# Suffix sums of the prefix's log gates: two fp32r products of GpSimd-made parts in place of one fp32 product

### What does this kernel compute?

```python
log_a = log_sigmoid(z_g @ w_gla_gate + b_gla_gate) / 16.0     # (L, 4 heads * 64)
G = cumsum(log_a within each 64-frame chunk)
G_tot = G[:, :, -1]
k_dec = k * exp(G_tot[:, :, None] - G)                        # suffix sums of log_a in the exponent
dS = einsum('bnthk,bnthv->nbhkv', k_dec, v)
a_chunk = exp(G_tot)
S = a_chunk * S + dS                                          # scanned over all chunks
o = einsum('bnthk,nbhkv->bnthv', q, S_all)
```

### What was edited?

GpSimd copies the log gates of a prefix tile, carry included, to an fp32r high part, and subtracts that from them for an fp32r low part. TensorE multiplies both parts by an fp32r copy of the triangle into the same bank. GpSimd also makes that copy of the two triangles, once. The two own tiles keep the fp32 product. To make room in SBUF, the scrap output of the squares loses its own bf16 buffer and goes in fp32 to the buffers of the output gate and of the scores, `kv_e` shares a buffer with the keys, and ScalarE's evacuation of the output gate waits for one semaphore more.

```diff
-    rg = [sbuf(f"rg{t}", [P, 512]) for t in range(TILES)]
+    rg_all = sbuf("rg", [P, D])
+    rg = [rg_all[:, 512 * t:512 * t + 512] for t in range(TILES)]
...
+    def squares(after_attention):
+        return s_all[:, 0:D] if after_attention else rg_all[:, :]
...
+    later_parts = sbuf1("later_parts", [P, 2 * P], F32R)
...
-    squares = sbuf1("squares", [P, D], BF16)
...
+    la_hi, la_lo = (sbuf1(n, [P, KEYW], F32R) for n in ("la_hi", "la_lo"))
...
         pool.tensor_copy(gains[:, :], raw[0][:, 512:512 + 3 * KT]).then_inc(gain_ok, 1)
+        pool.wait_ge(cst_in, 16 * CONSTS)
+        pool.tensor_copy(later_parts[:, :], cst[:, HEAD_CST + 2 * P:HEAD_CST + 4 * P]).then_inc(later_ok, 1)
+        for n in range(TILES, NT):
+
+            pool.wait_ge(carry_ok, n - TILES + 1)
+            pool.wait_ge(suf_mm, n)
+            pool.tensor_copy(la_hi[:, :], la[n % 2][:, :]).then_inc(la_hi_ok, 1)
+            pool.wait_ge(la_hi_ok, n - TILES + 1)
+            pool.tensor_tensor(la_lo[:, :], la[n % 2][:, :], la_hi[:, :].bitcast(F32), ALU.subtract).then_inc(la_lo_ok, 1)
...
         def evac_r(t):
             wait_product(act, r_mm, 0, t, TILES - 1, ("R", 3))
+            act.wait_ge(att_sq, 1)
...
             pe.wait_ge(carry_ok, n - TILES + 1)
-            rows, sums = (OLD, later_old) if n == NT - 1 else (slice(0, P), later)
-
-            pe.matmul(SUF[:, 0:KEYW], sums[rows, :], la[i][rows, :], start=True, stop=True).then_inc(suf_mm, 1)
+            pe.wait_ge(la_lo_ok, n - TILES + 1)
+            if n == TILES:
+                pe.wait_ge(later_ok, 1)
+            rows, o = (OLD, P) if n == NT - 1 else (slice(0, P), 0)
+            sums = later_parts[rows, o:o + P]
+            pe.matmul(SUF[:, 0:KEYW], sums, la_hi[rows, :], start=True, stop=False)
+            pe.matmul(SUF[:, 0:KEYW], sums, la_lo[rows, :], start=False, stop=True).then_inc(suf_mm, 1)
```

More of the change, by code:

```diff
@@ L190, in program @@
     raw_t2 = sbuf1("raw_t2", [P, D])
-    kv_e = sbuf1("kv_e", [P, 256])
     q = [m[:, 512:1024] for m in mix]
-    s = [sbuf1(f"s{i}", [P, 4, KEYS]) for i in range(2)]
-    tmp = s[0][:, :, :].rearrange("p h k -> p (h k)")[:, 0:512]
-    tmp_k = s[1][:, :, :].rearrange("p h k -> p (h k)")[:, 0:KV_HEADS * HD]
+    s_all = sbuf1("s", [P, 8 * KEYS])
+    s = [s_all[:, 4 * KEYS * i:4 * KEYS * i + 4 * KEYS].rearrange("p (h k) -> p h k", h=4) for i in range(2)]
+    tmp = s_all[:, 0:512]
+    tmp_k = s_all[:, 4 * KEYS:4 * KEYS + KV_HEADS * HD]
+    def squares(after_attention):
+        return s_all[:, 0:D] if after_attention else rg_all[:, :]
     p_meta = [sbuf1(f"p_meta{i}", [P, 4 * META]) for i in range(2)]
@@ L223, in program @@
     k_n = [sbuf1(f"k_n{i}", [P, KZW]) for i in range(3)]
+    kv_e = k_n[0][:, 0:256]
+    sbuf1("u_gap", [P, 48])
     u = [sbuf1(f"u{i}", [P, KEYW]) for i in range(2)]
@@ L229, in program @@
         q_t = [early.enter_context(nc.sbuf_tensor(f"q_t{t}", [P, 2, 4, CHUNK], F32)) for t in range(TILES)]
+    sbuf1("kd_gap", [P, 16])
     kd_hi = [sbuf1(f"kd_hi{i}", [P, KEYW], F32R) for i in range(2)]
     kd_lo = [sbuf1(f"kd_lo{i}", [P, KEYW], F32R) for i in range(2)]
+    la_hi, la_lo = (sbuf1(n, [P, KEYW], F32R) for n in ("la_hi", "la_lo"))
     first.close()
@@ L314, in program @@
     gate_mm, abs_ok, exp_ok, ln_ok = sem("gate_mm"), sem("abs_ok"), sem("exp_ok"), sem("ln_ok")
-    la_ok = sem("la_ok")
+    la_ok, la_hi_ok, la_lo_ok, later_ok = (sem(n) for n in ("la_ok", "la_hi_ok", "la_lo_ok", "later_ok"))
     suf_mm, dec_ok, carry_ok, kd_ok, kd_hi_ok = (
@@ L607, in prep_squares @@
                 act.wait_ge(att_sq, TILES)
-            act.activation(squares[:, :], raw_t[tok_slot(pi)][:, :], ACT.Square, scale=D ** -0.5,
+            act.activation(squares(pi >= TILES + 2), raw_t[tok_slot(pi)][:, :], ACT.Square, scale=D ** -0.5,
                            accum_out=x_ms[pi % 2]).then_inc(x_sq, 1)
@@ L685, in att_squares @@
                 o = 512 * t + 256 * c
-                e = act.activation(squares[:, o:o + 256], mix_att[t][:, 256 * c:256 * c + 256], ACT.Square,
+                e = act.activation(squares(t)[:, o:o + 256], mix_att[t][:, 256 * c:256 * c + 256], ACT.Square,
                                    accum_out=a_ss[:, 2 * t + c:2 * t + c + 1])
```

### What did one profiled run look like?

How to read it: one execution, slowest core, us unless ns; L and a number is a source line. 1 busy time by engine, 2 the same in 40 slices (tenths; PEclk the granted TensorE clock), 3 DMA queues, 4 the chain that set the end, 5 groups by cost and what they waited for, 6 DMA issues and landing times.

```text
span 400.4 us, 7200 instructions; the slowest of 8 cores (399.0 to 400.4 us)
## 1 busy us (share of the span) xinstructions
PE 386.1 (96%) x2731; PEld 352.1 (88%) x2731; DVE 283.7 (71%) x559; ACT 263.3 (66%) x524; POOL 0.4 (0%) x5
## 2 busy tenths in 40 slices
PE   4899999999999999999999999999999999999994
PEld 3787887798999999999689999999999998888883
DVE  3667975589898999988876885766767657544335
ACT  4787868799988888667555876647474647443314
POOL 0000000000000000000000000000000000000000
PEclk9999999999999999999999999999999999999998
DMA  7999940089857675116935478664747486876002
GB/s 201 313 290 292 336 155 0 5 247 258 225 167 206 170 200 159 52 29 179 304 119 163 113 255 259 202 214 132 232 149 255 121 280 212 246 228 204 6 2 106
DMA packets 21459, 72.93 MB, mean 182 GB/s; under 512 B 2384, under 2 KB 3120, under 8 KB 21424
## 3 DMA queue, kind: packets, MB, share of 16 engines
q1 hardware_dynamic: 21136, 72.07, 59.7%
q10 hardware_dynamic: 288, 0.39, 0.3%
HBM read 71.40 MB, written 1.05 MB: 181 GB/s over the span
## 4 chain that ended last, share of the span: by engine, by line
PE 80%; DMA 8%; DVE 5%; ACT 3%; issue 2%; SPq 1%; ACTq 0%; DVEq 0%
PE bank L1864 10%; PE bank L1866 10%; PE bank L1865 10%; PE bank L1912 5%; PE bank L1911 5%; PE bank L1913 5%; DMA raw_t<-own_tok 4%; PE bank L1446 3%; PE bank L1448 3%; PE bank L1447 3%; PE bank L1637 3%; PE bank L1639 3%; PE bank L1638 3%; DMA raw<-w_in 2%; DMA raw<-w_out 2%; PE bank L1494 2%
## 5 line engine op out<-in xcount | busy, mean ns | idle before, releaser
L970 DVE SCALAR_TENSOR_TENSOR wl<-raw,gains,wh 128x512 fp32r<-128x512 f32 (+1 forms) x127 | 91.9, 779 | 18.6 <-ACT wh L573 18.4
L573 ACT ACTIVATE wh<-raw,gains 128x512 fp32r<-128x512 f32 (+1 forms) x127 | 85.5, 740 | 21.5 <-DMA raw<-w_gu 8.9
L1864 PE MATMUL bank<-ht_hi,wh 128*128 128x256 f32 x352 | 97.5, 277 | 0.1
L1865 PE MATMUL bank<-ht_lo,wh 128*128 128x256 f32 x352 | 97.2, 276 | 0.0
L1866 PE MATMUL bank<-ht_hi,wl 128*128 128x256 f32 x352 | 97.2, 276 | 0.0
L1864 PEld LDWEIGHTS bank<-ht_hi,wh 128*128 128x128 f32 x352 | 66.1, 188 | 0.5 <-issue 0.5
L1865 PEld LDWEIGHTS bank<-ht_lo,wh 128*128 128x128 f32 x352 | 66.1, 188 | 0.0
L1866 PEld LDWEIGHTS bank<-ht_hi,wl 128*128 128x128 f32 x352 | 66.1, 188 | 0.0
L968 DVE TENSOR_TENSOR wl<-raw,wh 128x1024 fp32r<-128x1024 f32 x22 | 26.7, 1224 | 21.9 <-ACT wh L571 21.8
L571 ACT ACTIVATE wh<-raw 128x1024 fp32r<-128x1024 f32 x22 | 23.1, 1060 | 26.5 <-PE bank L1913 15.8
L1446 PE MATMUL bank<-kz_hi,p_hi 128*128 128x272 f32 x120 | 36.1, 300 | 0.1
(11 more groups left out here) (244 smaller groups left out, 766.7 us busy)
## 6 DMA issues: line engine op xcount, KB each, us to landing
raw<-w_gu SPq DMA_DIRECT2D x44, 512.0 KB, 5.7
raw<-w_down SPq DMA_DIRECT2D x22, 512.0 KB, 4.7
raw_t<-pre_tok SPq DMA_DIRECT2D x16, 512.0 KB, 5.3
raw<-w_in SPq DMA_DIRECT2D x15, 512.0 KB, 9.0
raw_f<-pre_feat SPq DMA_DIRECT2D x15, 512.0 KB, 6.9
raw<-w_out SPq DMA_DIRECT2D x8, 512.0 KB, 5.6
home<-w_in SPq DMA_DIRECT2D x4, 512.0 KB, 13.4
home<-w_kz SPq DMA_DIRECT2D x4, 272.0 KB, 10.7
```

The source lines that it names most:

```text
L573: e = act.activation(hi[:, o:o + w], src[:, o:o + w], ACT.Copy, scale=g)
L970: e = dve.scalar_tensor_tensor(out=lo[:, c], in0=src[:, c], scalar=g, in1=hi[:, c].bitcast(F32), op0=ALU.mult, op1=ALU.subtract)
L1864: pe.matmul(out, w_hi, hi, start=k == 0 and m % 2 == 0, stop=False)
L1865: pe.matmul(out, w_hi, lo, start=False, stop=False)
```

### What were the times without the change?

| | before |
|---|---|
| median of 3 runs | 401.93 us |
| profiled execution, its own time | 402.21 us |
| its span on the slowest core | 400.4 us |
| TensorE busy | 386.1 us (96%) |
| VectorE busy | 283.7 us (71%) |
| ScalarE busy | 263.3 us (66%) |
| GpSimd busy | 0.4 us |
| TensorE's share of the chain that ended last | 80% |
| suffix products of the prefix (L1617) | 30 records for 15 products, median 379 ns each |

### What happened to the run time?

Change in run time: +0.83%.

| | before | after |
|---|---|---|
| median | 401.93 us (3 runs) | 405.56 us (6 runs, 404.99 to 406.81) |
| ratio to before | | 1.0083, 95% interval 1.0063 to 1.0102 |
| profiled execution, its own time | 402.21 us | 406.13 us |
| its span on the slowest core | 400.4 us | 404.0 us |
| median of the eight cores' spans, profiled execution | 399.65 us | 401.95 us |

The change makes the kernel slower by 0.8%. The ten executions of the kernel before were timed beside the experiments. Its profiled execution has a median core span at the upper end of theirs, so against it alone a gain looks 0.45 us larger, and a loss as much smaller.

The account below looks back on a forecast made before the run. The prediction took TensorE to bound the kernel where the change acts: 401.9 us, less 2.4 for shorter products, plus 0.2 for the tightest tile, gave 399.7 us, range 398.4 to 402.4 us.

Parts of the forecast that it names:

- TensorE bounds the stretch, so the product's price is the price of the change: From about 114 to 178 us the waits are almost wholly back-to-back matmuls; later TensorE-bound stages should pass the gain on.
- 0.2 us in one tile: Charge for GpSimd's work delaying the suffix product in the tightest prefix tile, 169.69 to 171.15, which leaves 1.46 us.
- 0.20 us gained in each of twelve tiles, 2.4 us: Suffix pair shrinks from 0.43 to 0.23 us in the twelve of fifteen prefix tiles where it is on the chain.
- The price of the product: Suffix product in prefix tiles: two slow fp32 passes, 0.43 us, become two fp32r products, put at 0.23 us.
- GpSimd needs 1.2 to 1.8 us and fits into a slack of 1.5 to 2.9 us: Copy and subtraction with hand-overs, between VectorE's carry and the suffix product; claimed to fit in nearly all tiles.
- The slack of every second tile, put at about 1.85 us: Time left for GpSimd between VectorE's carry and the suffix product in every second tile.
- The early tiles matter to neither side: Three early suffix pairs, where ScalarE and VectorE end the waits, were given no gain.
- The other side: a slow GpSimd makes TensorE wait in six or seven tiles, 406 us: GpSimd needs 2.8 us for its two instructions, so tight tiles each make TensorE wait about 1 us, eating the gain.

### Why was the prediction wrong?

**Main cause.** GpSimd's subtraction holds up VectorE. In twelve of fourteen tiles it starts 0.10 to 0.11 us before VectorE's subtraction for the low part of the decayed keys, and there that instruction takes 0.91 or 0.92 us in place of 0.48; in the other two it stays at 0.48. Its mean went from 485 to 853 ns, 5.1 us in all; VectorE's whole busy time rose by 6.0 us with an unchanged count of instructions. With the old fp32 product kept and GpSimd's two instructions run beside it on constants, nothing but the last tile waiting for them, the ratio to before was 1.0110 (1.0070 to 1.0149) and the mean of the instruction was 851 ns. With GpSimd idle in the loop and the two short products kept, it was 484 ns and the ratio was 0.9982 (0.9953 to 1.0010). The buffers that the change moved, and ScalarE's one more wait, are in both of these kernels, and the second shows no loss, so they are not the cause; what they cost or give by themselves was not measured.

Point by point:

- *TensorE bounds the stretch, so the product's price is the price of the change.* This step failed, in two ways. It priced GpSimd's work only as a delay of the product, 0.2 us in one tile, and put what it does to VectorE at nothing; with the old product kept, GpSimd's work alone cost 3.3 us on the median core (399.2 to 402.5). And VectorE was itself near the bound: 59.0 us busy of the 65 between 110 and 175 us before, 61.8 after. In about every second tile it has weights to split or the output gate to finish, and there the 0.43 us more on one instruction came out as 0.42 us or more between one suffix product and the next (6.62 to 7.04 us); in tiles without that work it was hidden. The chain of waits showed matmuls back to back; it didn't show how little VectorE was behind.
- *0.20 us gained in each of twelve tiles, 2.4 us.* Mis-sized. With the short products kept and GpSimd idle the median core gained 0.8 us (399.2 to 398.4; 1.4 us by the profiled executions alone). The price of the product was right: in a tile bound by TensorE, the second matmul behind the pair began 0.36 us after its start in place of 0.55. The distance to the next tile's product shrank by more, up to 0.32 us (6.53 to 6.21), since the matmuls of the outer product also came 113 ns apart in place of 118; why was not tested. In a tile with VectorE's extra work it did not shrink at all (6.62 to 6.62). So the price was put on twelve tiles, where only about half could use it.
- *GpSimd needs 1.2 to 1.8 us and fits into a slack of 1.5 to 2.9 us.* Right as a duration: 1.41 us from the start of the copy (134.22) to the end of the subtraction (135.63). Apart from the first prefix tile, TensorE on the slowest core never waited for the parts in the stretch. The slack of every second tile, put at about 1.85 us, was 1.77 to 1.78 us in the trace before, and in the second prefix tile only 0.70 us; with the first tile made as before, TensorE waited 0.6 us for the parts of the second.
- *The early tiles matter to neither side.* Wrong for the first. It was left out of the sum, yet there GpSimd waited behind a 1,024-column subtraction of VectorE and took 1.58 us, and TensorE stood 1.46 us. With the old product in that tile alone, and GpSimd's two instructions left out there, the ratio fell from 1.0083 to 1.0062, with overlapping intervals, and the median core span by 1.0 us, from 401.9 to 402.5 over six executions to 401.0 to 401.2 over six.
- *The other side: a slow GpSimd makes TensorE wait in six or seven tiles, 406 us.* The time came close, by another mechanism. GpSimd wasn't slow. TensorE's waits in the tiles were for VectorE: 2.5 us in five waits of the gate product for the turned gate input, which VectorE makes right behind the held instruction.

Where the time went, medians of the cores in the profiled executions: up to the third suffix product the changed kernel lost 1.2 us (100.46 to 101.62), and none with the first tile made as before (100.44). From the third product to the fifteenth it lost 1.5 us (76.48 to 77.97): the short products alone gave 0.95 us (75.53), and GpSimd's work took 2.3 us beside the old product (78.76) and 2.4 us beside the new ones. Behind the fifteenth nothing changed by more than 0.3 us. The losses of the two test kernels on whole spans, 3.3 us for GpSimd beside the old product and 1.0 us for the first tile, can't be added up: the first includes GpSimd's work in that tile.

The slowest core rose further, 400.4 to 404.0 us. It is one of two cores whose granted clock was 0.79 between 88 and 96 us: right behind TensorE's wait, for 3.4 us, the records give 1.2 GHz in place of 2.4, with matmuls 0.23 us apart in the chain instead of 0.11 to 0.13. From the first suffix product to the second these two cores took 5.3 us, the others 4.1. Whether the wait brings the clock down was not settled: the six other cores waited 1.4 to 1.5 us as well and kept 1.00, with the old product in the first tile all cores kept 1.00 there in the profile, and in 3 of 10 executions of the kernel before a core had a mean clock below 0.994 too.

### What carries over to other kernels?

Before work goes to an idle GpSimd, list what VectorE runs beside it, and price every VectorE instruction with two SBUF inputs that could start behind a GpSimd instruction as longer by up to what is left of that one (here 0.63 us were left, and 0.43 us were paid). One with a single SBUF tensor was held in one tile too, 0.70 us in place of 0.35. Then look at the busy share of VectorE step by step and not over the stretch: here it was 91% busy on average (59.0 of 65 us) and already the bound in its fuller steps, where a shorter matmul gave nothing and 0.43 us on VectorE became 0.42 us of the kernel. If GpSimd has to do it, start it so that it comes second; that wasn't tried here.

### What did the runs show of the hardware?

- When VectorE and GpSimd hold each other up, who pays depends on who starts first, to 0.1 us. GpSimd's copy, 0.13 us behind the VectorE instruction that decays the keys, grew from 0.40 to 0.59 us itself and cost VectorE 20 ns. GpSimd's subtraction, 0.11 us ahead of VectorE's for the low part, stayed at 0.74 us and cost VectorE 0.43 us (0.48 to 0.91).
- A VectorE instruction with one SBUF tensor (and one number per partition) was held up too. In the second prefix tile of the kernel with the old product and GpSimd beside it, VectorE's instruction for the high part of the decayed keys (`kd_hi`), begun 0.23 us behind GpSimd's subtraction, took 0.70 us in place of 0.35:

```profile
93.72 0.79 POOL L523 TENSOR_TENSOR la_lo<-cst,la_hi 128x256 fp32r<-128x256 f32 x1
93.95 0.70 DVE L1089 TENSOR_SCALAR kd_hi<-k_n,stat 128x256 fp32r<-128x256 f32 x1
```

- GpSimd's 128x256 fp32r subtraction took 0.74 us, its copy 0.40 us where nothing held it up.
- The records name no releaser for such a hold-up: the held instruction only looks slower, and the chain of waits puts part of it down as "issue" (0.64 us of it, from 135.20 to 135.84 us, while the subtraction that began at 135.00 us was held). A longer mean of an instruction that the diff doesn't touch is the sign of it.
